# A hybrid decoder layer on eight cores: small constants in one load, gate weights loaded later, and new lengths and delays for the planner

## The chip, the cores and the metric

The kernel runs on the eight cores of one Trainium2 chip. Every core has its own copy of the program and its own half of one sequence of the batch. The metric is the time of the slowest core in microseconds; lower is better. Engine names: PE is TensorE, DVE is VectorE, ACT is ScalarE, POOL is GpSimd, SP is SyncE, which only issues loads and stores.

## The reference

One layer, with a final norm; everything is float32, of shape (4, 4096, 1024):

```
h = RMSNorm(x);  [q | k | v | u | g] = h @ W_in        # 1024 -> 5 x 512
A = DiffAttn(q, k, v) with ALiBi                       # 4 heads, two softmax maps each, causal
u = conv4(u);  R = RG-LRU(u) * gelu(g)                 # sigmoid gates of 8 blocks, scan over time
x = x + concat(A, R) @ W_out
x = x + relu(RMSNorm(x) @ W_up)^2 @ W_down             # 1024 -> 4096 -> 1024
y = RMSNorm(x)
```

## The kernel before

A core computes keys, values and the recurrence for all 4096 positions of its sequence (eight chunks of 512, named c), but queries, gates g, W_out and the MLP only for its own 2048 (every second block of 128). For each chunk there are 16 projection groups: k, v and u four each, q and g two each. A group is eight matmuls of 512 columns (q and g: sixteen of 256) into one of three PSUM banks F; it is cut into halves a and b. The attention of chunk c is a list of score units (544 in all): four score matmuls S<-QP,K (L765), an exponential on ACT (L882, L886), four value matmuls O<-V,PT (L786). The recurrence has gate matmuls of 512 columns F<-UCB,wgate_b (L716), a convolution on DVE (L1053), a scan, and square roots and gelu on ACT in one block per chunk (L869, L871). The MLP runs in two halves f, with weight sets WS loaded by POOL, 18 sets in all; the buffers of the chunks' weights have to be free before. The sum of squares of a norm is sixteen matmuls against ones (L648), its broadcast a matmul F<-D,ones_f (L680).

In the start SP loads chunk 0 of x (into RI), the K weights (into K), chunk 1 of x (into LM) and the V weights (into V), two halves each; then q weights once chunk 0 is read (into RI again), and u and g weights once chunk 1 is read and squared. Casts of weights with the norm's gain (L820, L984, L1285) go round DVE, ACT and POOL by row block: 0, 3, 6 on DVE, 1, 4, 7 on ACT, 2, 5 on POOL. They read the gain in the tile `pv`, and so wait for the constants. ACT issues the loads of the constants: `pv` (all vectors), `idb` (identity and mask, bf16), `BT` (ALiBi biases), `v1sb` (a column of ones). All four count on one semaphore `d_const`.

The order of the work is made at build time. `make_plan` lists every item with its engine, length, priority and what it waits for, and `Plan.run` plays the list through: each engine takes the ready item of the lowest priority number, and a follower on another engine becomes ready `LAT` after its predecessor's end. The resulting order of each engine is the order of its instructions in the program, with waits on semaphores between engines; nothing is reordered at run time. Where the plan has PE idle for over 1 us ahead of a group, it puts fillers there (L664, matmuls against ones, `(gap - 0.5) / 0.06` of them), which run ahead of the group's own waits; 170 more stand at the very start (L793).

Of the kernel before, what the change touches and what calls it, by code (L numbers as in the profile page):

```python
# [10 lines left out]
BF = mybir.dt.bfloat16  # L11
# [14 lines left out]
NPC = 58 + 256  # L26
# [42 lines left out]
class Plan:  # L69
# [9 lines left out]
    def run(self):  # L79
# [44 lines left out]
        while events:  # L124
# [3 lines left out]
            if what == "end":  # L128
# [3 lines left out]
                if it[5]:  # L132
                    seq += 1
                    events.append((now + LAT, seq, "free", self.bank[it[5]]))
                busy[it[0]] = False
                for u in followers.get(k, []):
                    missing[u] -= 1
                    if missing[u] == 0:
                        seq += 1
                        lat = LAT  # L140
# [23 lines left out]
LAT = 0.15  # L164
# [34 lines left out]
def make_plan():  # L199
# [40 lines left out]
    for c in range(NC):  # L240
# [7 lines left out]
        group(("st", c), 1.0, 2, [("sq", c, 0)], [("sq", c, 1)])  # L248
# [3 lines left out]
        group(("bc", c), 1.4, 2, [("d4", c)])  # L252
# [6 lines left out]
        for h in range(4):  # L259
            group(("k", c, h), 1.735, base, sources(c, WK, 0) + (bc if c or h > 1 else []), sources(c, WK, 1))  # L260
            P.add("DVE", ("kev", c, h), 0.61, 0, [fin(("k", c, h)), ("rb", c)] + (casts(WK, WG) if c >= 4 else []),
                  give=("k", c, h))
        for s in range(4):
            group(("v", c, s), 1.735, base + 1, sources(c, WV, 0) + bc, sources(c, WV, 1))
            P.add("ACT" if v_on_act(c) else "DVE", ("vev", c, s), 0.6 if v_on_act(c) else 0.67, 0,
                  [fin(("v", c, s)), ("pw", c)] + (casts(WV) if c >= 4 else []), give=("v", c, s))
        for i in range(2):
            group(("q", c, i), 2.05, base + 2, both(c, WQ) + bc)
            P.add("DVE", ("qev", c, i), 0.61, 0, [fin(("q", c, i)), ("rb", c)], give=("q", c, i))
        for cg in range(4):  # L270
            m = 4 * c + cg
            two = [(mm // 4, mm % 4) for mm in ([m - 2] if m >= 2 else [])]
            group(("u", c, cg), 1.735, base + 3, sources(c, WU, 0) + bc + [("conv",) + t for t in two], sources(c, WU, 1))
# [4 lines left out]
            P.add("DVE", ("conv", c, cg), 2.3, 1, [("tap", c, cg)])  # L278
            P.add("POOL", ("ucb", c, cg), 1.2, 0.5, [("conv", c, cg)] + [fin(("z",) + t + (1,)) for t in two])
            for w in range(2):  # L280
                old = (([("sc", c - 1, cg)] if w == 0 else [("mx", c - 1), ("car", c - 1)]) if c else casts(WQ))
                group(("z", c, cg, w), 0.23, 2, [("ucb", c, cg)] + old)
# [5 lines left out]
            P.add("DVE", ("sc", c, cg), 1.55, 1.1, [("bx", c, cg)] + ([("car", c - 1)] if c else [("fl", 0)]))  # L288
        if c == 0:
            P.add("DVE", ("fl", 0), 0.15, 1, [("W", 0, cg) for cg in range(4)])  # L290
        for i in range(2):
            group(("g", c, i), 2.05, base + 4, both(c, WG) + bc + ([("mx", c - 1)] if c else []))
            P.add("DVE", ("gev", c, i), 0.61, 0, [fin(("g", c, i)), ("rb", c)] + ([("mx", c - 1)] if c else []),
                  give=("g", c, i))
        P.add("ACT", ("sg", c), 6.6, 1.6, [("W", c, cg) for cg in range(4)] + [("gev", c, i) for i in range(2)])
# [4 lines left out]
    P.add("POOL", ("vone", 0), 1.0, -0.5, casts(WV) + [("places", 0)])  # L300
# [6 lines left out]
    for i in range(4 * NC):  # L307
# [6 lines left out]
        group(("tp", i), 0.15, 2, [("ab", i)])  # L314
# [24 lines left out]
    for f in range(2):  # L339
        for tt in range(2):  # L340
# [4 lines left out]
            for n in range(8):  # L345
                g = ("wo", f, tt, n)
                group(g, 1.735, 200 + 100 * f, slices(9 * f) + mixed)
                P.add("DVE", ("woe", f, tt, n), 0.61, 0, [fin(g), ("xrd", f, tt)], give=g)
                P.add("POOL", ("hm", f, tt, n), 0.85, 1, [("woe", f, tt, n)])
        for k in range(4):  # L350
            Su, Sd = 9 * f + 1 + 2 * k, 9 * f + 2 + 2 * k
            for tt in range(2):
                for n in range(8):
# [4 lines left out]
                    group(g, 1.735, 200 + 100 * f + 10 * (2 * k + 1) + tt, slices(Su) +  # L358
# [5 lines left out]
                for n in range(8):  # L364
                    g = ("dn", f, k, tt, n)
                    group(g, 1.735, 200 + 100 * f + 10 * (2 * k + 2) + tt, slices(Sd) +
# [3 lines left out]
        for w in range(2):  # L370
            for tt in range(2):
# [5 lines left out]
                group(("mst", f, w, tt), 1.0, 2, [("sx", f, w, tt, 0)], [("sx", f, w, tt, 1)])  # L377
# [4 lines left out]
                group(("mbc", f, w, tt), 1.4, 2, [("md4", f, w, tt)])  # L382
# [40 lines left out]
def build_program(debug=False):  # L423
# [9 lines left out]
    pvec = din("pvec", [128, NPC])  # L433
    wgate = din("wgate", [128, 8, 128])
    cbf = din("cbf", [128, 256], BF)
    btab = din("btab", [128, 128])
    v1 = din("v1", [128, 4], BF)
# [10 lines left out]
    with ExitStack() as es:  # L448
# [7 lines left out]
        pv = sb("pv", [128, NPC])  # L456
        idb = sb("idb", [128, 256], BF)
# [3 lines left out]
        BT = sb("BT", [128, 128])  # L461
        v1sb = sb("v1sb", [128, 4], BF)
# [340 lines left out]
        def act_program(e):  # L803
            w = Lane(e)
            e.dma_start(out=pv[:], in_=pvec[:, :]).then_inc(d_const, 16)
            e.dma_start(out=idb[:], in_=cbf[:, :]).then_inc(d_const, 16)
            e.dma_start(out=BT[:], in_=btab[:, :]).then_inc(d_const, 16)
            e.dma_start(out=v1sb[:], in_=v1[:, :]).then_inc(d_const, 16)
            def constants():
                w.wait_ge(d_const, 64)  # L810
# [141 lines left out]
        def dve_program(e):  # L952
# [9 lines left out]
            def constants():  # L962
                w.wait_ge(d_const, 64)
# [284 lines left out]
        def pool_program(e):  # L1248
# [13 lines left out]
            def places():  # L1262
# [5 lines left out]
                e.dma_start(out=wgate_b[:], in_=wgate[:, :, :]).then_inc(d_gate, 16)  # L1268
# [7 lines left out]
            def late_ones():  # L1276
                casts_done(w, WV)
                w.wait_ge(d_const, 64)
                e.tensor_copy(out=V[:, 0, :, 128:129], in_=v1sb[:].unsqueeze(2))
                e.memset(V[:, 16:32, :, 128:129], 1.0).then_inc(s_cpool, 1)  # L1280

            def weight(g, c8):
                w.wait_ge(d_const, 64)
# [270 lines left out]
```

## Time and profile before

| | us |
|---|---|
| median of 3 runs | 1145.17 (1143.22 to 1145.25) |
| the profiled execution | 1144.09 |
| its span, slowest core (core 2) | 1143.0 |
| spans of the eight cores | 1135.0 to 1143.0 |
| busy in the span: PE, DVE, ACT, POOL | 1071.8, 592.5, 622.2, 276.1 |

The busy time of PE counts matmuls that are pipelined, so 94% busy is not 94% of its peak. The time of an execution is that of its span and about a microsecond around it. In the profile a name such as WIN or F stands for all its buffers.

### The profile page before, as it was taken

How to read it: one execution, taken by the hardware profiler on the slowest of the kernel's cores; microseconds unless marked ns; L12 is line 12 of the kernel's file. 1: busy time of each engine (PE TensorE's matmuls, PEld its weight loads, DVE VectorE, ACT ScalarE, POOL GpSimd, SP SyncE). 2: the span in 40 equal slices, each digit the busy share in tenths (PEclk: the TensorE clock that was granted, in tenths of full speed). 3: DMA queues.
4: the chain of work that ended last, by engine and by line, in shares of the span. 5: the costliest groups of instructions: out<-in, count | busy, mean ns of one | idle time of the engine just before them, and what ended most of it. 6: DMA issues, size and time to landing. Idle time of an engine off the chain costs nothing.

```text
span 1143.0 us, 25178 instructions; the slowest of 8 cores (1135.0 to 1143.0 us)
## 1 busy us (share of the span) xinstructions
PE 1071.8 (94%) x8915; PEld 657.7 (58%) x9043; DVE 592.5 (52%) x1147; ACT 622.2 (54%) x924; POOL 276.1 (24%) x358
## 2 busy tenths in 40 slices
PE   6988888899999999999799999999999999999995
PEld 6555557577767677787677544444444444444443
DVE  2586878766665566546422444334437343344335
ACT  2548688699997989989888412121222221111221
POOL 3244555444352333313311100000003200000000
PEclk9998999999999999999899999999999999999998
DMA  9811010120020200043400653333337333333303
GB/s 272 264 19 20 13 27 14 25 39 2 2 38 2 39 2 2 2 76 75 149 2 2 186 109 74 74 74 74 74 74 213 84 73 75 74 74 74 74 1 147
DMA packets 11497, 77.67 MB, mean 68 GB/s; under 512 B 1392, under 2 KB 1776, under 8 KB 3440
## 3 DMA queue, kind: packets, MB, share of 16 engines
q0 software_dynamic: 7056, 44.31, 20.3%
q1 hardware_dynamic: 3744, 31.46, 7.8%
q8 instruction: 76, 1.25, 0.4%
q14 instruction: 45, 0.37, 0.1%
q10 hardware_dynamic: 576, 0.29, 0.1%
HBM read 111.97 MB, written 8.39 MB: 105 GB/s over the span
## 4 chain that ended last, share of the span: by engine, by line
PE 76%; DVE 10%; issue 7%; POOL 2%; ACT 2%; DMA 2%; DVEq 0%; ACTq 0%; POOLq 0%
PE F L655 51%; PE O L786 10%; PE S L765 9%; PE F L710 4%; DVE UC L1053 3%; DMA v1sb<-v 2%; PE F L648 1%; POOL UC L1301 1%; DVE OC L1105 1%; DVE K L1189 1%; PE F L716 1%; DVE UB L1043 1%; DVE JK L1119 0%; PE S L768 0%; DVE RI L1076 0%
## 5 line engine op out<-in xcount | busy, mean ns | idle before, releaser
L886 ACT ACTIVATE PT<-S,BT 128x512 bf16<-128x512 f32 x512 | 323.7, 698 | 47.4 <-PE S L765 37.9
L786 PE MATMUL O<-V,PT 128*128 128x129 bf16 x2176 | 212.6, 221 | 17.7 <-ACT PT L886 4.8
L765 PE MATMUL S<-QP,K 128*128 128x128 bf16 x2176 | 210.3, 220 | 3.6 <-ACT PT L886 1.6
L786 PEld LDWEIGHTS O<-V,PT 128*128 128x128 bf16 x2176 | 149.4, 98 | 63.4 <-issue 35.9
L922 ACT ACTIVATE AM<-R 128x512 bf16<-128x512 f32 x64 | 40.2, 629 | 238.2 <-DVE R L1157 238.2
L1157 DVE SCALAR_TENSOR_TENSOR R<-F,RBM 128x512 f32<-128x512 f32 x128 | 88.3, 691 | 130.7 <-PE F L655 128.6
L765 PEld LDWEIGHTS S<-QP,K 128*128 128x128 bf16 x2176 | 146.4, 98 | 16.4 <-issue 4.7
L655 PE MATMUL F<-AM,WS 128*128 128x512 bf16 x613 | 150.2, 379 | 4.1 <-DVE K L1165 1.0
L655 PE MATMUL F<-LM,WS 128*128 128x512 bf16 x624 | 153.1, 379 | 0.9
L655 PE MATMUL F<-X,WIN 128*128 128x512 bf16 x478 | 121.9, 382 | 9.2 <-POOL WIN L1285 6.3
L655 PE MATMUL F<-HM,WS 128*128 128x512 bf16 x502 | 112.1, 379 | 0.9 <-DVE X L1147 0.4
L655 PE MATMUL F<-V,WS 128*128 128x512 bf16 x503 | 110.7, 379 | 0.5
L1355 POOL DMA_DIRECT2D WS<-wml x36 | 19.8, 552 | 360.3 <-PE F L655 306.5
L655 PEld LDWEIGHTS F<-AM,WS 128*128 128x128 bf16 x640 | 61.2, 98 | 76.9 <-issue 8.7
L655 PEld LDWEIGHTS F<-LM,WS 128*128 128x128 bf16 x640 | 61.5, 98 | 70.9
L1053 DVE SCALAR_TENSOR_TENSOR UC<-UB,pv,UC 128x512 f32<-128x512 f32 x96 | 81.7, 853 | 24.9 <-POOL UC L1301 17.4
L655 PEld LDWEIGHTS F<-HM,WS 128*128 128x128 bf16 x512 | 50.0, 98 | 61.1 <-issue 1.6
L655 PEld LDWEIGHTS F<-V,WS 128*128 128x128 bf16 x512 | 50.1, 98 | 60.4 <-issue 0.6
L922 ACT ACTIVATE LM<-R 128x512 bf16<-128x512 f32 x64 | 40.2, 630 | 70.2 <-DVE R L1157 70.2
L1165 DVE TENSOR_TENSOR K<-F,K 128x512 f32<-128x512 f32 x64 | 44.2, 691 | 61.6 <-PE F L655 57.7
L1165 DVE TENSOR_TENSOR X<-F,X 128x512 f32<-128x512 f32 x64 | 44.2, 691 | 60.0 <-PE F L655 55.4
L655 PEld LDWEIGHTS F<-X,WIN 128*128 128x128 bf16 x512 | 46.5, 98 | 49.3 <-issue 12.1
(124 smaller groups left out, 1229.9 us busy)
## 6 DMA issues: line engine op xcount, KB each, us to landing
WS<-wml POOLq DMA_DIRECT2D x36, 1024.0 KB, 12.9
X<-xb POOLq DMA_DIRECT2D x12, 512.0 KB, 7.2
K<-win SPq DMA_DIRECT2D x4, 1024.0 KB, 16.3
X<-xo SPq DMA_DIRECT2D x2, 2048.0 KB, 13.6
K<-xo SPq DMA_DIRECT2D x2, 2048.0 KB, 18.1
yT<-X SPq DMA_DIRECT2D x4, 1024.0 KB, 7.0
yT<-K SPq DMA_DIRECT2D x4, 1024.0 KB, 3.9
RI<-xb SPq DMA_DIRECT2D x2, 1024.0 KB, 11.1
```

The costliest lines, as they stand in the source:

```text
L648: ins = e.matmul(B[:, s:s + 1], lhsT=src[:, c0 + c, s * 128:(s + 1) * 128], rhs=ones_bf[:, 0:1], start=(half == "a" and s == 0 and c == 0) ...
L655: ins = e.matmul(B, lhsT=lhs(c), rhs=rhs(c), start=(c == 0), stop=(c == 7))
L710: ins = e.matmul(B[:, y * 256:(y + 1) * 256], lhsT=WIN[wi][:, j, b0:b0 + 128], rhs=own(XC[:, j, :]), start=(j == 0), stop=(j == 7))
L716: ins = e.matmul(B[:], lhsT=wgate_b[:, 2 * cg + v, :], rhs=UCB[cg % 2][:], start=True, stop=True)
L765: ins = e.matmul(B[:, c0:c0 + 128], lhsT=kT, rhs=Qp[:, q0:q0 + 128], start=(x == 0 and m == 0), stop=(x == 1 and m == 1 and not is_diag(n)))
L786: ins = e.matmul(O[:, m, o0:o0 + 129], lhsT=Pt[:, p0:p0 + 128], rhs=V[:, kb, h, :], start=(u == 0 and x == 0), stop=(x == 1 and is_diag(n)))
L886: ins = e.activation(out=Pt[:], in_=B[:], func=AF.Exp, bias=BT[:, col:col + 1], scale=0.125)
L922: e.activation(out=act_place(f, n, tt), in_=R[q % NR][:], func=AF.Square).then_inc(s_upa, 1)
L1053: ins = e.scalar_tensor_tensor(out=o[:], in0=u[:, 1 + k:513 + k], scalar=pcol(PC_CW + cg * 4 + k), in1=o[:], op0=ALU.mult, op1=ALU.add)
L1157: e.scalar_tensor_tensor(out=R[q % NR][:], in0=F[bank["up", f, k, tt, n]][:], scalar=0.0, in1=RBM[tt][:], op0=ALU.max, op1=ALU.mult).then_ ...
L1165: e.tensor_tensor(out=X1[f][:, tt, n, :], in0=F[bank["dn", f, k, tt, n]][:], in1=X1[f][:, tt, n, :], op=ALU.add).then_inc(s_dne, 1)
L1355: e.dma_start(out=WS[Sx % 2][:, 4 * part:4 * part + 4, :], in_=wml[Sx % 9][:, 4 * part:4 * part + 4, :]).then_inc(d_ws[Sx % 2], 16)
```

## The change

Three edits. First, the four constant tensors come as one DRAM tensor `consts` of 572 float32 columns in one load; `pv`, `idb`, `BT` and `v1sb` become slices of its tile `CST`, and waits on `d_const` wait for 16. Second, POOL issues the load of the gate weights `wgate` in `late_ones`, behind the V casts, not at the start. Third, the planner's one delay becomes a table by the engine that hands over, and some 25 lengths are changed. These are representative lines; among the other lengths are q 2.05 to 1.75 as for g, the MLP's groups 1.735 to 1.727, its sums `mst` and broadcasts `mbc` like `st` and `bc`, conv 2.3 to 2.5, sc 1.55 to 1.42, z 0.23 to 0.217, tp 0.15 to 0.12 and vone 1.0 to 1.6.

```
-LAT = 0.15
+LAT = {"PE": 0.24, "ACT": 0.2, "DVE": 0.16, "POOL": 0.2, "SP": 0.1, "DQ": 0.1}
...
-                        lat = LAT
+                        lat = LAT[it[0]]
                         if items[u][0] == it[0]:
                             lat = 0.0 if u[0] == k[0] else 0.06
...
-        group(("st", c), 1.0, 2, [("sq", c, 0)], [("sq", c, 1)])
+        group(("st", c), 0.82, 2, [("sq", c, 0)], [("sq", c, 1)])
...
-        group(("bc", c), 1.4, 2, [("d4", c)])
+        group(("bc", c), 0.88, 2, [("d4", c)])
...
-            group(("g", c, i), 2.05, base + 4, both(c, WG) + bc + ([("mx", c - 1)] if c else []))
+            group(("g", c, i), 1.75, base + 4, both(c, WG) + bc + ([("mx", c - 1)] if c else []))
...
-        P.add("ACT", ("sg", c), 6.6, 1.6, [("W", c, cg) for cg in range(4)] + [("gev", c, i) for i in range(2)])
+        P.add("ACT", ("sg", c), 6.9, 1.6, [("W", c, cg) for cg in range(4)] + [("gev", c, i) for i in range(2)])
...
-        pv = sb("pv", [128, NPC])
-        idb = sb("idb", [128, 256], BF)
+        CST = sb("CST", [128, NPC + 258])
+        pv, BT = CST[:, 0:NPC], CST[:, NPC + 128:NPC + 256]
+        idb, v1sb = CST[:, NPC:NPC + 128].bitcast(BF), CST[:, NPC + 256:NPC + 258].bitcast(BF)
...
-            e.dma_start(out=pv[:], in_=pvec[:, :]).then_inc(d_const, 16)
-            e.dma_start(out=idb[:], in_=cbf[:, :]).then_inc(d_const, 16)
-            e.dma_start(out=BT[:], in_=btab[:, :]).then_inc(d_const, 16)
-            e.dma_start(out=v1sb[:], in_=v1[:, :]).then_inc(d_const, 16)
+            e.dma_start(out=CST[:], in_=consts[:, :]).then_inc(d_const, 16)
             def constants():
-                w.wait_ge(d_const, 64)
+                w.wait_ge(d_const, 16)
...
-                e.dma_start(out=wgate_b[:], in_=wgate[:, :, :]).then_inc(d_gate, 16)
                 for i in range(NQP):
                     ins = e.memset(QP[i][:], 0.0)
...
             def late_ones():
                 casts_done(w, WV)
-                w.wait_ge(d_const, 64)
-                e.tensor_copy(out=V[:, 0, :, 128:129], in_=v1sb[:].unsqueeze(2))
+                e.dma_start(out=wgate_b[:], in_=wgate[:, :, :]).then_inc(d_gate, 16)
+                w.wait_ge(d_const, 16)
+                e.tensor_copy(out=V[:, 0, :, 128:129], in_=v1sb.unsqueeze(2))
```

The new plan moves instructions on every engine. Three places follow; lines of the changed file are numbered three to six lower.

PE in the start, from the second sum of squares of chunk 0 to the first attention scores. F<-X,WIN with 512 columns is k (and u later), F<-WIN,X is v, 256 columns is q. Before:

```order
L648 MATMUL F<-ones_bf,SQ 128x1 x16
L664 MATMUL F<-ones_bf 128x128 x16
L655 MATMUL F<-WIN,X 128x512 x24
L680 MATMUL F<-D,ones_f 128x512
L655 MATMUL F<-WIN,X 128x512 x4
L655 MATMUL F<-X,WIN 128x512 x4
L655 MATMUL F<-WIN,X 128x512 x4
L655 MATMUL F<-X,WIN 128x512 x4
L710 MATMUL F<-X,WIN 128x256 x32
L655 MATMUL F<-X,WIN 128x512 x4
L765 MATMUL S<-QP,K 128x128 x4
```

And of the change, the same place:

```order
L645 MATMUL F<-ones_bf,SQ 128x1 x16
L661 MATMUL F<-ones_bf 128x128 x36
L652 MATMUL F<-WIN,X 128x512 x4
L677 MATMUL F<-D,ones_f 128x512
L652 MATMUL F<-WIN,X 128x512 x28
L652 MATMUL F<-X,WIN 128x512 x16
L707 MATMUL F<-X,WIN 128x256 x32
L652 MATMUL F<-X,WIN 128x512 x8
L762 MATMUL S<-QP,K 128x128 x4
```

There are 20 more fillers ahead of the v groups, the broadcast of chunk 1 stands 20 matmuls earlier, and 8 more k matmuls of chunk 1 stand ahead of q.

POOL in the start, from the casts of x and K weights on, with the issue of the gate load. RS is the root of the norm; V<-v1sb and V<-CST is the column of ones. Before:

```order
L1285 TENSOR_SCALAR WIN<-K,pv 128x512 x2
L1260 CAST X<-LM 128x512 x2
L1285 TENSOR_SCALAR WIN<-V,pv 128x512
L1291 TENSOR_TENSOR RS<-SM,mhalf 128x4
L1285 TENSOR_SCALAR WIN<-V,pv 128x512
L1279 COPY V<-v1sb 128x4
L1280 MEMSET V 128x64
L1285 TENSOR_SCALAR WIN<-RI,pv 128x512 x2
```

And of the change, the same place:

```order
L1279 TENSOR_SCALAR WIN<-K,CST 128x512 x2
L1254 CAST X<-LM 128x512 x2
L1285 TENSOR_TENSOR RS<-SM,mhalf 128x4
L1279 TENSOR_SCALAR WIN<-V,CST 128x512 x2
L1271 DMA wgate_b<-wgate 128x1024
L1273 COPY V<-CST 128x4
L1274 MEMSET V 128x64
L1279 TENSOR_SCALAR WIN<-RI,CST 128x512 x2
```

The root of chunk 1 moved ahead of both V casts, and the gate load, which stood ahead of everything here, moved behind them.

PE at its first MLP matmuls, F<-AM,WS and F<-LM,WS (W_out of the first half). Before, this is at row 1174 of 1642, after the scores of 424 units:

```order
L765 MATMUL S<-QP,K 128x128 x4
L716 MATMUL F<-UCB,wgate_b 128x512
L655 MATMUL F<-AM,WS 128x512 x4
L765 MATMUL S<-QP,K 128x128 x4
L786 MATMUL O<-V,PT 128x129 x4
L765 MATMUL S<-QP,K 128x128 x4
```

And of the change, at row 1059 of 1665, after the scores of 370 units:

```order
L762 MATMUL S<-QP,K 128x128 x4
L652 MATMUL F<-AM,WS 128x512 x4
L762 MATMUL S<-QP,K 128x128 x4
L652 MATMUL F<-LM,WS 128x512 x4
L762 MATMUL S<-QP,K 128x128 x4
L783 MATMUL O<-V,PT 128x129 x4
L713 MATMUL F<-UCB,wgate_b 128x512
```

The projections of the last chunks and with them the MLP moved forward against the attention. From here to the last O matmul there stand 232 MLP matmuls, 124 before; behind ACT's last block of square roots there are 169 score units, 117 before. Fillers on PE (without the 170 at the start) are 313, 233 before.

## Rows read from the trace of the kernel before

**Rows 1.** The page, part 4: share of the span by engine along the chain.

```profile
PE 76%; DVE 10%; issue 7%; POOL 2%; ACT 2%; DMA 2%; DVEq 0%; ACTq 0%; POOLq 0%
```

**Rows 2.** Stages: length; PE, PEld, DVE, ACT, POOL busy; granted clock, DMA share, GB/s.

```profile
0.00:60.00 60.00, 49.19 (x495) 34.80 (x500) 24.02 (x59) 25.54 (x36) 17.40 (x35) 0.94 0.82 255
60.00:230.00 170.00, 146.58 (x1363) 98.24 (x1383) 132.21 (x286) 123.54 (x177) 85.71 (x103) 0.97 0.11 20
230.00:540.00 310.00, 300.55 (x3514) 229.44 (x3553) 189.74 (x408) 281.82 (x440) 111.56 (x140) 1.00 0.14 26
540.00:580.00 40.00, 33.02 (x404) 26.91 (x405) 13.82 (x24) 35.16 (x53) 12.58 (x10) 0.91 0.30 107
640.00:1104.00 464.00, 458.39 (x2234) 210.92 (x2277) 194.32 (x290) 100.98 (x143) 34.78 (x52) 1.00 0.42 90
```

**Rows 3.** DMA issues of the whole span: count, KB each, median us to landing.

```profile
pv<-pvec ACTq DMA_DIRECT2D x1, 157.0 KB, 8.7
BT<-btab ACTq DMA_DIRECT2D x1, 64.0 KB, 16.7
v1sb<-v ACTq DMA_DIRECT2D x1, 1.0 KB, 19.4
wgate_b<-wgate POOLq DMA_DIRECT2D x1, 256.0 KB, 13.6
WS<-wml POOLq DMA_DIRECT2D x36, 1024.0 KB, 12.9
```

**Rows 4.** The chain in order of time: start us, us, what.

```profile
2.47 19.37 DMA v1sb<-v
```

**Rows 5.** In order of time, 15 to 31 us: start, us, instruction, [idle before it].

```profile
15.19 1.91 ACT L833 ACTIVATE SQ<-RI 128x2048 bf16<-128x2048 f32 x1 [2.29 <-DMA RI<-xb]
21.98 0.20 ACT L812 ACTIVATE c<-pv 128x4 f32<-128x4 f32 x1 [4.88 <-DMA v1sb<-v]
25.98 1.48 PE L655 MATMUL F<-X,WIN 128*128 128x512 bf16 x3 [6.33 <-POOL WIN L1285]
28.97 6.09 PE L655 MATMUL F<-X,WIN 128*128 128x512 bf16 x24
```

**Rows 6.** Two stretches of 10 us, columns as in rows 2.

```profile
20.00:30.00 10.00, 4.02 (x8) 1.68 (x10) 3.87 (x12) 3.27 (x8) 4.23 (x5) 0.68 1.00 346
90.00:100.00 10.00, 8.75 (x49) 5.06 (x48) 2.40 (x5) 8.71 (x10) 2.90 (x5) 0.66 0.01 2
```

**Rows 7.** SP issues of 2.6 to 3.6, 6 to 7, 17.6 to 19 us.

```profile
K<-win SPq DMA_DIRECT2D x1, 1024.0 KB, 19.2
V<-win SPq DMA_DIRECT2D x1, 1024.0 KB, 28.9
RI<-win SPq DMA_DIRECT2D x1, 1024.0 KB, 23.3
```

**Rows 8.** In order of time, 35 to 45 us, as rows 5.

```profile
35.54 1.91 ACT L833 ACTIVATE SQ<-LM 128x2048 bf16<-128x2048 f32 x1 [3.87 <-PE F L648]
37.35 1.93 ACT L820 ACTIVATE WIN<-V,pv 128x512 bf16<-128x512 f32 x3
39.81 5.12 PE L655 MATMUL F<-WIN,X 128*128 128x512 bf16 x23 [0.76 <-ACT WIN L820]
```

**Rows 9.** In order of time, SP, 37 us.

```profile
37.52 0.81 SPq L1412 DMA_DIRECT2D LM<-win  x2
```

**Rows 10.** In order of time, PE, the first gate matmul.

```profile
65.87 0.38 PE L716 MATMUL F<-UCB,wgate_b 128*128 128x512 bf16 x1
```

**Rows 11.** In order of time, PE, q groups of one chunk.

```profile
149.12 3.65 PE L710 MATMUL F<-X,WIN 128*128 128x256 bf16 x32 [0.63 <-ACT RI L858]
```

**Rows 12.** In order of time, PE, fillers of the tail.

```profile
1125.56 2.45 PE L664 MATMUL F<-ones_bf 128*128 128x128 bf16 x41
```

**Rows 13.** Waits of PE, 60 to 230 us: total, times, longest.

```profile
PE F L722 <- DVE AB L1133: 3.2, 3, 1.4
```

**Rows 14.** The page, part 5: exponentials of the scores.

```profile
L886 ACT ACTIVATE PT<-S,BT 128x512 bf16<-128x512 f32 x512 | 323.7, 698 | 47.4 <-PE S L765 37.9
```

## What I expect, and why

> **What bounds the kernel now.** I read the chain of the page first, then the table by stage, then the opening in order of time, and last the waits of TensorE (PE). PE is 76% of the chain that ended last [rows 1]; what can be won is therefore mostly time in which it stands. By stage [rows 2] that is 10.8 us in the first 60 (60.00 less 49.19 busy), 23.4 from 60 to 230, 9.4 from 230 to 540 and 7.0 from 540 to 580. The MLP, 640 to 1104, is a closed stream of matmuls (5.6 us of standing in 464) and can give next to nothing; the reader should look at the start and at 60 to 230.
>
> In the start, ScalarE issues four loads of constants, and every reader waits for all four. The first, third and last land 8.7, 16.7 and 19.4 us after their issue [rows 3]; the last, of 1 KB, so lands at 2.47 + 19.37 = 21.84 us, and the chain has exactly this piece [rows 4]. ScalarE's second squaring ended at 15.19 + 1.91 = 17.10, so it stood 4.88 us. From the landing to the first projection matmul at 25.98 the constants, POOL's root and the weight casts pass, 4.1 us [rows 5]. PE stood 6.3 us before that matmul, and its granted clock from 20 to 30 us is 0.68 of full speed, a mix of the two levels 1.2 and 2.4 GHz [rows 6]. Behind the constants the weights are waiting their turn: the second half of K lands about 22 (19.2 us after an issue near 3), the second half of V about 34.8 (28.9 us after an issue near 5.9) [rows 7].
>
> **The change, part by part.**
>
> *One load.* It has 128 rows of 2,288 bytes, 286 KB in place of 157 + 64 + 64 + 1. Its landing is bounded by pv's, 157 KB in as many rows (issued near 1.1, 9.8 us), and by that of the third load, which ends the first 285 KB (issued near 2.0, 18.7) [rows 3]. I take 10 to 15, since the last of the four shows that rows cost, not bytes alone: 1 KB in 128 rows came 3.1 us behind the 64 KB before it (21.84 less 18.7). With anything below 17.1 ScalarE comes to its constants without a wait, its two squarings being ahead of them before and after. So they start at 17.1 instead of 21.98, −4.9 us; with 18.7 it would be −3.3.
>
> *What that shift meets.* First K matmuls: 25.98 less 4.8, 21.2. The run of 24 matmuls needs the second half of K, 22, and two casts of ScalarE on it, 1.3 us (three take 1.93 [rows 8]): 23.5, where it started at 28.97. PE's fillers now end near 20 and the stand before the first matmul is about 1 us, so I expect full clock: three matmuls took 1.48 us and the run of 24 took 6.09 [rows 5], against 5.12 for 23 in a later run [rows 8], 0.22 each; that is 0.8 + 0.8 = 1.6 us to be given back. Then V decides: its second half lands at 34.8, less what the gate weights no longer take ahead of it (256 KB at this stretch's 255 GB/s [rows 2], 1.0 us), so 33.8; two casts, 1.3 us, end at 35.1. Before, the V matmuls started at 39.81, held by ScalarE's casts from 37.35, themselves behind a squaring from 35.54 [rows 8]. So −4.7 us there.
>
> The new order of PE puts 28 V matmuls behind the broadcast, then 16 K matmuls of chunk 1, then q; what stood behind q now stands ahead of it and fills the same time. The loads of the u and g weights went out at 37.52 and later, behind that squaring [rows 9]; they go out some 6 us earlier but queue behind the q weights, so they come 2 to 3 us earlier, and the u matmuls, behind q, can bear that. I take **−4.5 us** for the start; bounds −3.0 (the load at 18.7, the late weights limit) and −6.0 (the clock given back too).
>
> *Gate weights later.* Their load is now issued by POOL behind the V casts, near 36. Queued behind the issue are the column of ones, which only the first O matmul needs, behind the q groups, and two q casts; these wait for q weights landing near 41 (23.3 us after an issue near 17.7) [rows 7], which covers the issue: 0, and without this cover no more than one POOL instruction of its kind, under 1 us. The load landed 13.6 us after its issue [rows 3], so at 50; its first reader is the gate matmul at 65.87 [rows 10], now near 61. The cover is 11 us.
>
> At this place a rule of the Trainium skill speaks against the change. The MLP weights, 1 MB each and issued by POOL too, land in 12.9 us at the median over 36 loads, with VectorE at work [rows 3], so no row shows a load starved by VectorE. "SBUF — State Buffer", section "SBUF: two separate sides", says that GpSimd writes the descriptors of the loads that it issues, and is locked out of the shared port while VectorE runs an operation in a two-port mode, so that the load seems blocked. By the rows the sum is 0; by that rule the load would be late, and every microsecond beyond 11 would count. It is the last of the rivals.
>
> *The plan.* The order of every engine is made by a list scheduler at build time, from lengths and a hand-over delay. Far off were the lengths of a q or g group (2.05, now 1.75; the trace has 32 matmuls, two groups, in 3.65 us [rows 11]), of the sum of squares (1.0 to 0.82) and of the broadcast (1.4 to 0.88). In each chunk PE's work was overstated by 4 x 0.30 + 0.18 + 0.52 = 1.9 us, so the plan saw groups end later than they do. The new order does the late chunks' projections earlier: 232 instead of 124 MLP matmuls stand ahead of the last O. No work is added but fillers, 233 to 313 at 0.06 us (41 take 2.45 [rows 12]): 4.8 us if nothing covered them. They stand where the plan sees a gap: 20 more before the V matmuls, which wait for V weights, the others in chunk 0 and 27 new ones ahead of the MLP's second up part. These 27 uncovered are 1.6 us.
>
> How long the new order stands no row says; so bounds. Gain: a fifth of the 23.4 + 9.4 + 7.0 us, 8 us. Loss: also 8, all the new fillers uncovered and 3 us of standing. The nearest row is the largest of PE's waits of 60 to 230, on VectorE's AB: 3.2 us in three pieces of at most 1.4 [rows 13]. Many small waits on a hand-over are the kind that a truer delay moves work into, but each is small. I take **−1.5 us**, an estimate between those ends.
>
> Sum: −4.5 − 1.5 = −6.0. The profiled execution took 1144.09 us around a span of 1143.0, so it would be 1138.1; the median of the runs is 1145.17, 1.1 above it, so 1139.2. I say 1139.
>
> **The rivals.**
>
> *The new order gives much:* −4.5 − 8 from 1145.17, 1132.7. For it: the many small stands, and a granted clock of 0.66 at 90 to 100 us [rows 6], where full speed alone is worth 3.4 us. Against: in 60 to 230 VectorE is busy 132 of 170 us [rows 2], so in places it is the limit.
>
> *The start gives nothing:* the one load lands no earlier than the four did, or the late weights pin everything, 1144 to 1145. Against: V weights land at 34.8 and their matmuls start at 39.81, so loads are not what is late now.
>
> *Slower: ScalarE bounds the late attention.* With projections done ahead, 169 of the 544 score tiles stand behind ScalarE's last square roots, 117 before. Each costs it 698 ns [rows 14], so 52 more are 36 us. If they meet what 540 to 580 shows, where nothing else is ready for PE, PE stands 7.0 of 40 us at a clock of 0.91 [rows 2]: 17.5% + 9% of 36 us, 9.6 us, hence 1148.8. It decides from 31 us (45 tiles) on, which eat the 6.0 won and 2.3 more. Against: the order has 108 more MLP matmuls (23 us) for that stretch.
>
> *Gate weights late,* by the rule above: they would have to land at 66 instead of 50 to cost 5 us, 1144. No row speaks for it.
>
> **How the numbers follow.** Forecast 0.50 (its own range 1136 to 1142); order gives much 0.20; start gives nothing 0.15; slower 0.12; gate weights late 0.03. A measurement of this kernel tells about 0.2%, 2.3 us, from no change. Faster by more: the first two and a little of the rest, 0.72. Within: 0.15. Slower: 0.13. The range runs from beyond the second case to just short of the slow one: 1130 to 1147.
>
> **What would show it.** One load landing before 17.1 and no stand of ScalarE ahead of its constants; K matmuls from 21 to 22, V matmuls from 33 to 36; a clock near 1.0 at 20 to 30 us; a gate matmul that no load holds up. PE's standing of 60 to 230 at 19 to 24 us means that the plan did little, below 15 is the second case. The prediction is wrong if PE stands over 12 us between the last square roots and the end of attention, or if the V matmuls start near 39 again.

## The result

The changed kernel is faster by 1.4%: the ratio of its time to that of the kernel before is 0.9859, 95% interval 0.9834 to 0.9884, so 16 us (13 to 19) off 1144. Three of its six executions had one die at a lower clock and are left out, here and in all ratios below; the other three took 1125.86, 1127.54 and 1130.65 us. The profiled execution is the 1130.65 one, with a span of 1129.6 us; it stands 13.4 us below the profiled one of before.

The prediction said 1139, with 1130 to 1147. It had the direction, and missed the size by nearly three times.

First the stages of the profile after, with the columns of [rows 2]. These rows, like those of before, are of the slowest core (core 5 here, core 2 before). Where it matters, medians over the eight cores of the same execution are given beside them, since one core alone can mislead, as will be seen.

```profile
0.00:60.00 60.00, 54.82 (x566) 37.72 (x566) 30.11 (x66) 29.79 (x41) 20.83 (x39) 1.00 0.80 255
60.00:230.00 170.00, 149.99 (x1440) 102.27 (x1438) 132.56 (x289) 126.12 (x183) 82.33 (x101) 0.97 0.12 20
230.00:540.00 310.00, 293.68 (x3389) 224.35 (x3388) 195.73 (x393) 273.60 (x418) 118.35 (x145) 0.98 0.18 39
540.00:580.00 40.00, 39.91 (x490) 29.51 (x488) 14.62 (x42) 33.99 (x51) 9.41 (x13) 1.00 0.01 2
640.00:1104.00 464.00, 461.69 (x2375) 214.88 (x2373) 195.07 (x297) 100.34 (x141) 35.90 (x52) 1.00 0.40 87
```

TensorE (PE) is busy 54.82 of the first 60 us, where it was 49.19 [rows 2]. 540 to 580, which stood 7.0 us, is full. But 230 to 540 now stands 16.3 us where it stood 9.4 (medians over the eight cores: 13.1 and 9.4): the hole has moved there (below). The profile of before lacks 128 of PE's matmul records, so its busy times are a little too low; weight loads are all there, and the table of the experiments counts by them.

Then the opening, in order of time, which answers to [rows 5] and [rows 8]. Columns: start, length, instruction, and in brackets the idle time of its engine and what ended it.

```profile
14.05 1.91 ACT L827 ACTIVATE SQ<-RI 128x2048 bf16<-128x2048 f32 x1 [1.44 <-DMA RI<-xb]
15.87 0.19 ACT L806 ACTIVATE c<-CST 128x4 f32<-128x4 f32 x1
16.51 2.17 PE L661 MATMUL F<-ones_bf 128*128 128x128 bf16 x36
19.09 1.02 PE L652 MATMUL F<-X,WIN 128*128 128x512 bf16 x4 [0.41 <-POOL WIN L1279]
20.21 1.33 ACT L814 ACTIVATE WIN<-K,CST 128x512 bf16<-128x512 f32 x2 [2.14 <-DMA K<-win]
20.81 5.46 PE L652 MATMUL F<-X,WIN 128*128 128x512 bf16 x24
...
29.42 0.72 ACT L814 ACTIVATE WIN<-V,CST 128x512 bf16<-128x512 f32 x1 [0.73 <-DMA V<-win]
31.78 1.02 PE L652 MATMUL F<-WIN,X 128*128 128x512 bf16 x4 [0.38 <-POOL WIN L1279]
32.67 1.33 ACT L814 ACTIVATE WIN<-V,CST 128x512 bf16<-128x512 f32 x2 [2.53 <-DMA V<-win]
33.49 6.21 PE L652 MATMUL F<-WIN,X 128*128 128x512 bf16 x28
34.69 0.76 POOL L1271 DMA_DIRECT2D wgate_b<-wgate  x1 [0.96 <-ACT WIN L814]
39.54 3.62 PE L652 MATMUL F<-X,WIN 128*128 128x512 bf16 x16
42.99 3.66 PE L707 MATMUL F<-X,WIN 128*128 128x256 bf16 x32
```

ScalarE (ACT) reaches its constants at 15.87 us without a wait, 6.1 us earlier than before, and now it is the weights that it waits for: 2.14 us for K's second half, 2.53 us for V's. The first K matmul starts at 19.09 (25.98 before), the run of V matmuls at 33.49, behind four at 31.78 (39.81 before). Two loads in the list of issues (count, KB each, us to landing), beside [rows 3]:

```profile
CST<-consts ACTq DMA_DIRECT2D x1, 286.0 KB, 8.5
wgate_b<-wgate POOLq DMA_DIRECT2D x1, 256.0 KB, 10.2
```

The one load of 286 KB lands as fast as `pv`'s 157 KB did. The gate weights, issued at 34.69, are there at 44.9; their first reader is at 58.2.

And the place where PE still stands, the columns of [rows 2] and then the waits of PE from 230 to 540 us:

```profile
500.00:520.00 20.00, 14.48 (x170) 12.13 (x168) 8.23 (x8) 18.86 (x27) 9.29 (x6) 0.83 0.04 8
520.00:540.00 20.00, 15.52 (x184) 12.66 (x182) 5.47 (x17) 13.10 (x23) 2.72 (x4) 0.83 0.62 212
```

```profile
PE O L783 <- ACT PT L880: 5.6, 2, 5.5
PE O L783 <- issue: 3.8, 1, 3.8
```

Ten of these 40 us are standing on this core (3.6 to 10.0 on the eight, median 6.8), and the granted clock is 0.83, between its two levels. The 5.5 us are ScalarE's last block of square roots and gelu; behind it only attention is ready for PE, until the residual of the first MLP part has landed.

### The profile page after: what moved, and what is told of

It is laid out like the page before. It is cut to its first block, busy times and chain, and to the rows that moved or that the text cites. A ratio compares the mean times of both kernels' runs of the same rounds, so it can differ in the third digit from the quotient of the medians.

```text
span 1129.6 us, 25463 instructions; the slowest of 8 cores (1117.5 to 1129.6 us)
## 1 busy us (share of the span) xinstructions
PE 1073.7 (95%) x9123; PEld 663.0 (59%) x9123; DVE 598.1 (53%) x1147; ACT 622.3 (55%) x924; POOL 273.5 (24%) x358
## 3 DMA queue, kind: packets, MB, share of 16 engines
q8 instruction: 76, 1.25, 0.4%
## 4 chain that ended last, share of the span: by engine, by line
PE 74%; DVE 10%; DMA 6%; issue 6%; ACT 3%; POOL 1%; DVEq 0%; SPq 0%; ACTq 0%; POOLq 0%
PE F L652 50%; PE O L783 9%; PE S L762 8%; DMA X<-xb 3%; PE F L707 2%; DVE UC L1047 2%; DMA LM<-xb 2%; DMA LM<-win 2%; DVE OC L1099 1%; PE F L645 1%; DVE JK L1113 1%; DVE UB L1037 1%; PE F L713 1%; ACT SQ L827 1%; PE F L681 1%
## 5 line engine op out<-in xcount | busy, mean ns | idle before, releaser
L880 ACT ACTIVATE PT<-S,CST 128x512 bf16<-128x512 f32 x512 | 325.6, 696 | 48.6 <-PE S L762 46.0
L783 PEld LDWEIGHTS O<-V,PT 128*128 128x128 bf16 x2176 | 153.8, 99 | 61.5 <-issue 28.7
L652 PE MATMUL F<-AM,WS 128*128 128x512 bf16 x640 | 155.0, 380 | 1.7 <-DVE X L1159 1.2
L652 PE MATMUL F<-X,WIN 128*128 128x512 bf16 x512 | 128.4, 381 | 4.1 <-DVE K L1002 2.1
L652 PE MATMUL F<-HM,WS 128*128 128x512 bf16 x512 | 115.6, 379 | 0.0
L1047 DVE SCALAR_TENSOR_TENSOR UC<-UB,CST,UC 128x512 f32<-128x512 f32 x96 | 80.2, 836 | 17.2 <-POOL UC L1295 9.8
## 6 DMA issues: line engine op xcount, KB each, us to landing
X<-xo SPq DMA_DIRECT2D x2, 2048.0 KB, 15.4
```

The lines of the kernel that those rows point to most:

```text
L652: ins = e.matmul(B, lhsT=lhs(c), rhs=rhs(c), start=(c == 0), stop=(c == 7))
L783: ins = e.matmul(O[:, m, o0:o0 + 129], lhsT=Pt[:, p0:p0 + 128], rhs=V[:, kb, h, :], start=(u == 0 and x == 0), stop=(x == 1 and is_diag(n)))
L880: ins = e.activation(out=Pt[:], in_=B[:], func=AF.Exp, bias=BT[:, col:col + 1], scale=0.125)
L1047: ins = e.scalar_tensor_tensor(out=o[:], in0=u[:, 1 + k:513 + k], scalar=pcol(PC_CW + cg * 4 + k), in1=o[:], op0=ALU.mult, op1=ALU.add)
```

## The experiments

Every kernel is measured against the kernel before on the same chip. All ratios at a glance; "start" is the one load and the late gate weights, "x 1.1" is the change's table of delays with every entry about a tenth higher:

```
kernel                                       ratio    95% interval
the change: start, delays, lengths           0.9859   0.9834-0.9884
e1   one load only                           0.9951   0.9937-0.9965
e2   start only                              0.9948   0.9936-0.9960
e3   plan only (delays and lengths)          0.9920   0.9906-0.9933
e4   the change + 3 tiny unread loads        0.9866   0.9851-0.9881
e5   start, delays                           0.9879   0.9846-0.9911
e6   start, lengths                          0.9902   0.9872-0.9932
e7   the change, few fillers                 0.9837   0.9783-0.9892
e8   start, q and g lengths only             0.9970   0.9950-0.9990
e9   the change, delays x 0.9                0.9926   0.9901-0.9951
e13  the change, delays x 1.05               0.9805   0.9791-0.9820
e10  the change, delays x 1.1                0.9796   0.9754-0.9838
e14  the change, delays x 1.2                0.9820   0.9805-0.9834
e15  the change, delays x 1.4                0.9799   0.9785-0.9814
e11  the change, one delay of 0.20           0.9872   0.9830-0.9914
e17  start, delays x 1.1, old lengths        0.9872   0.9854-0.9890
e12  the change, residual loads in halves    0.9851   0.9808-0.9893
e16  e10 with residual loads in halves       0.9780   0.9766-0.9795
e18  e15 with residual loads in halves       0.9813   0.9798-0.9829
```

**The start (e1, e2).** e1 is the kernel before with this edit alone (and the slices and waits that go with it); e2 has the late gate load too, as in the change.

```
-            e.dma_start(out=pv[:], in_=pvec[:, :]).then_inc(d_const, 16)
-            e.dma_start(out=idb[:], in_=cbf[:, :]).then_inc(d_const, 16)
-            e.dma_start(out=BT[:], in_=btab[:, :]).then_inc(d_const, 16)
-            e.dma_start(out=v1sb[:], in_=v1[:, :]).then_inc(d_const, 16)
+            e.dma_start(out=CST[:], in_=consts[:, :]).then_inc(d_const, 16)
```

> The kernel before with one change only: the four loads of constants are one. Theory W (only the wait for the last small load goes): the first K matmul moves from 25.98 to about 21, the second halves of K and V land where they did, and the time falls by 4 to 5 us (ratio about 0.996). Theory R (the 384 rows of the three small loads also held up the weight loads that share the DMA engines): the second half of V lands 1 us or more earlier than 34.8, the first V matmuls stand at 34 or earlier, and the time falls by 6 us or more (ratio 0.995 or less).

> One load of constants and the gate weights later, with the old plan. Both theories give 1 us more than the one load alone, since 256 KB leave the front of the queue. If the new plan is worth about half of the 16 us of the change, this kernel stands at a ratio of 0.993; if the start is all of it, at 0.986.

One load is worth 5.6 us (4.0 to 7.2), and with the gate weights 5.9. The traces of e1 and then of e2, in order of time:

```profile
19.91 1.86 PE L651 MATMUL F<-X,WIN 128*128 128x512 bf16 x4
22.54 5.34 PE L651 MATMUL F<-X,WIN 128*128 128x512 bf16 x24
30.29 0.69 POOL L1278 TENSOR_SCALAR WIN<-V,CST 128x512 bf16<-128x512 f32 x1 [2.58 <-DMA V<-win]
32.42 5.34 PE L651 MATMUL F<-WIN,X 128*128 128x512 bf16 x24 [0.55 <-DVE WIN L977]
```

```profile
19.27 1.02 PE L651 MATMUL F<-X,WIN 128*128 128x512 bf16 x4 [0.63 <-POOL WIN L1278]
20.99 5.34 PE L651 MATMUL F<-X,WIN 128*128 128x512 bf16 x24
29.21 0.69 POOL L1278 TENSOR_SCALAR WIN<-V,CST 128x512 bf16<-128x512 f32 x1 [2.52 <-DMA V<-win]
```

In e1, V's first half is there at 30.3 instead of 31.6, and the V matmuls start 7.4 us earlier, at 32.42. The 1.3 us compare two single cores: the medians over eight are 30.7 and 31.4, and the cores of before lie between 30.4 and 33.0. In e2 it is there at 29.2 (median 29.1): the 256 KB of gate weights cost the loads behind them 1.1 us on these cores and 1.6 by the medians, where their size over the bandwidth said 1.0, but the end of the program does not show it. e1 also has four matmuls at the lower clock here (1.86 us against 1.02), as on two more of its eight cores; no core of e2 has.

**Rows or the wait (e4).** The changed kernel with this behind its one load:

```
+            for i in range(3):
+                e.dma_start(out=W[:, 0, 4 * i:4 * i + 2].bitcast(BF), in_=tiny[:, :]).then_inc(d_tiny, 16)
```

> The changed kernel with three extra loads of 1 KB in 128 rows each, issued by ScalarE right behind the one load and read by nobody (POOL waits for them long after they land). Theory W: nothing waits for them, so the time is that of the changed kernel (ratio 0.986). Theory R: their rows hold up the weight loads; the second half of V lands 1 us or more later than in the changed kernel (32.6), and the time is 1 to 2 us above it (ratio 0.987 to 0.988).

0.9866 against 0.9859: nothing. The loads themselves and the V weights in its trace:

```profile
W<-tiny ACTq DMA_DIRECT2D x3, 1.0 KB, 14.8
```

```profile
29.34 0.72 ACT L818 ACTIVATE WIN<-V,CST 128x512 bf16<-128x512 f32 x1 [0.88 <-DMA V<-win]
32.95 1.33 ACT L818 ACTIVATE WIN<-V,CST 128x512 bf16<-128x512 f32 x2 [2.89 <-DMA V<-win]
```

V's halves are there at 29.34 and 32.95, where the changed kernel had 29.42 and 32.67 (medians over eight cores: 29.3 and 32.3 in both). The tiny loads, issued from 1.5 to 3.9 us, take 14.8 us to land, so that a reader at 15.75, when this kernel asks for its constants, would still wait; the big loads beside them lose nothing that can be told. So theory R falls for rows of 8 bytes, and the wait alone can account for the gain of e1 (4 to 5 us expected, 5.6 measured). Two of the three loads that e1 removed had rows of 512 bytes, though; that these cost the big loads up to the 0.7 us by which V's first half came earlier is not excluded.

**The plan alone (e3).** The kernel before with the new `LAT` and the new lengths.

> Only the planner's delays and lengths change; constants and gate weights load as before. Theory additive: the plan alone gives what the whole change gave less the start, 6 to 9 us (ratio 0.992 to 0.995), with the start of the trace as before (first K matmul near 26). Theory of interplay (the plan places work where it fits only if the start is early): under 3 us, ratio 0.997 or more.

9.2 us (7.7 to 10.8). 0.9948 x 0.9920 is 0.9868: the two halves of the change add up to it. e3 has the start as before (first K matmul at 25.52). Where the plan wins is seen if one counts, for each stage, the time that PE's matmuls need when they follow one another without a wait at the full clock: its weight loads by form, times 0.2155 us for 512 columns (the 16 at 39.54 above, up to 42.99), 0.108 for 256, 0.056 for 128 and the attention's, 0.43 for a broadcast in float32, 0.025 for the sums of squares, fillers nothing. What is left of the stage is lost to waits, clock and fillers. In us, medians over the eight cores:

```
stage       before   e2 start   e3 plan   the change   e9 x0.9   e10 x1.1
0:60          30.8     25.4       31.3       24.4        23.8      24.0
60:100         9.4     11.0        7.4        7.0         7.8       6.9
100:230       23.6     23.2       25.6       26.7        28.4      23.9
230:480       20.2     20.4       15.8       13.9        17.6      13.0
480:640       20.5     20.5       16.8       16.9        18.1      16.1
640:1090       7.0      7.0        8.2        8.0         7.1       7.2
sum          111.5    107.5      105.1       96.9       102.8      91.1
```

From before to the change the typical core saves 6.3 us in 230 to 480, 3.6 in 480 to 640 and 2.4 in 60 to 100, and gives 3.1 back in 100 to 230; e3 alone does much the same. None of it is clock: from 60 to 640 us it is 0.99 to 1.00 on the cores of before and 0.98 to 0.99 on those of the change. The 0.66 of [rows 6] at 90 to 100 us stands on the profiled core 2 alone; its seven neighbours in that execution have 1.00 there, core 4 too, which stood longer (2.48 us against 1.25). In the change six of eight cores have 0.66 or 0.83 at 80 to 90 us. Core 4 of before, 90 to 100, then core 0 of the change, 80 to 90:

```profile
90.00:100.00 10.00, 7.52 (x76) 4.98 (x77) 4.81 (x11) 8.74 (x11) 3.01 (x6) 1.00 0.01 2
```

```profile
80.00:90.00 10.00, 8.11 (x94) 7.07 (x92) 4.67 (x11) 5.91 (x10) 1.88 (x4) 0.66 0.01 2
```

And only about half of it is standing. From 60 to 640 us the typical core loses 74.7 us before and 66.0 in the change (e3: 67.0), but it stands 37.1 and 32.8 (e3: 33.0). The other half of the gain lies in time that the profile counts as busy. How a wait can hide there is seen at 501 us of the change:

```profile
501.03 0.39 PE L783 MATMUL O<-V,PT 128*128 128x129 bf16 x4
501.25 0.39 PE L762 MATMUL S<-QP,K 128*128 128x128 bf16 x4
501.48 0.39 PE L783 MATMUL O<-V,PT 128*128 128x129 bf16 x4
```

Four attention matmuls are recorded with 0.39 us, and the next four start after 0.22. So a wait of up to 0.17 us behind such a group does not appear as standing. That the plan wins by taking such small waits away fits these numbers; it is argued here and not shown.

**Delays or lengths (e5, e6, e8).** e5 is e2 with the new `LAT`, e6 is e2 with the new lengths, e8 is e2 with two of them, q and g:

```
-            group(("q", c, i), 2.05, base + 2, both(c, WQ) + bc)
+            group(("q", c, i), 1.75, base + 2, both(c, WQ) + bc)
...
```

> The new start with the new hand-over delays, but the old lengths. The start alone stands at a ratio of 0.995 and the whole change at 0.986, so the plan is worth 9 to 10 us. Theory delay (a truer hand-over makes the plan start other work instead of waiting): this kernel holds at least two thirds of it, ratio 0.989 or less. Theory lengths: the delays alone give under 3 us, ratio 0.993 or more. In TensorE's order 184 MLP matmuls stand ahead of the last O, against 124 and 232.

> The new start with the new lengths, but the old delay of 0.15 for all. Theory lengths: ratio 0.989 or less. Theory delay: 0.993 or more; with 136 MLP matmuls ahead of the last O it would then look like the start alone. If the two parts add, this and the delays alone share 9 to 10 us.

> The new start and of the plan only the length of a q and g group, 2.05 to 1.75, with everything else old. If the overstated q and g groups were the fault of the old plan, as the prediction put it, this gives half of the plan's 9 to 10 us or more, ratio 0.991 or less. If not, it stays at the start's 0.995.

On top of the start the delays are worth 7.9 us (0.9948 to 0.9879) and the lengths 5.3; together 10.2. Neither reaches the whole, and with q and g alone the kernel stands at 0.9970, no better than the start alone and perhaps 2.5 us worse (the intervals just overlap). Of the lengths that I had named as the fault of the old plan, q and g are not it; those of the sum of squares and the broadcast were not run alone.

**Fillers (e7).** The changed kernel without 87 of its fillers:

```
+    for k in (('F', ('z', 0, 2, 0), 'ab'), ('F', ('q', 2, 1), 'a'), ('F', ('up', 1, 0, 0, 0), 'a')):
+        P.fill.pop(k, None)
+    P.fill['F', ('v', 0, 0), 'a'] = 16
```

> The changed kernel without its new fillers: none ahead of the gate group in chunk 0 (30), the q group of chunk 2 (10) and the MLP's second up part (27), and 16 instead of 36 ahead of the V groups. Theory clock (the fillers keep the granted clock up in 60 to 100 us, which was 0.66 over 90 to 100 before): the clock falls there and 2 us or more are lost. Theory order (the order alone did it): within 1 us of the changed kernel, perhaps 1 us faster, since the 27 fillers of 1.67 us stood behind a wait of their own.

No difference that can be told, though the interval is wide (from 3.8 us slower to 8.7 us faster than 0.9859). The clock at 90 to 100 us stays at 1.00 on all eight cores, so the new fillers do not keep it there, and nothing shows that they cost the 1.6 us that I feared.

**Truth, margin or luck (e9, e10, e11, e13, e14, e15, e17).** All but e17 are the changed kernel with another line, for e10:

```
-LAT = {"PE": 0.24, "ACT": 0.2, "DVE": 0.16, "POOL": 0.2, "SP": 0.1, "DQ": 0.1}
+LAT = {"PE": 0.26, "ACT": 0.22, "DVE": 0.18, "POOL": 0.22, "SP": 0.11, "DQ": 0.11}
```

> The changed kernel with every hand-over delay of its table a tenth lower (0.22, 0.18, 0.14, 0.18, 0.09, 0.09). Theory truth (the plan is better because its numbers are nearer to the chip's): a tenth more or less still leaves it near, ratio 0.985 to 0.988, and the half hour of work behind the last square roots changes little. Theory luck (a list plan moves by several microseconds for any small change of its numbers): the ratio lies anywhere from 0.982 to 0.993, and the three kernels of this kind differ from each other by 4 us or more.

> Every delay about a tenth higher (0.26, 0.22, 0.18, 0.22, 0.11, 0.11). Theory truth: ratio 0.985 to 0.988. Theory luck: anywhere from 0.982 to 0.993.

> One delay of 0.20 for every engine with the new lengths. If it matters that each engine has its own delay, this loses a good part of the plan's 9 us, ratio 0.989 or more; if only the size mattered (0.15 was too short), ratio 0.985 to 0.988.

> Every delay 5% above the change's table. Theory trend (a longer delay in the plan leaves more room for late hand-overs): between the change's ratio of 0.986 and the 0.980 of a tenth more, so 0.983. Theory scatter: anywhere from 0.979 to 0.993, most likely outside 0.982 to 0.985.

> Every delay 20% above the table. Theory trend: 0.980 or less. Theory scatter: anywhere from 0.979 to 0.993.

> Every delay 40% above the table (TensorE's 0.34). Theory trend: 0.980 or less, or turning back by no more than 2 us. Theory scatter: anywhere from 0.979 to 0.993.

> The new start, delays a tenth above the table, but the old lengths. With the new lengths this stood at a ratio of 0.980; with the old lengths and the table's own delays at 0.988. If the delays alone make the gain: 0.980 to 0.983. If true lengths are needed too: 0.986 or more.

(The "half hour of work" in the first of these is a slip for the stretch of work.) The theory of truth fails: a tenth less loses 7.7 us against the change and 5% more wins 6. The theory of luck in its plain form fails too: the four plans from x 1.05 to x 1.4 lie within 0.9796 to 0.9820, 3 us, all below the change and far below x 0.9. (x 1.05 came out below the 0.983 that I had expected of a trend.) What fits is a rise that ends in a plateau, with a scatter of 1 to 3 us on it. A reason may be that a plan with somewhat long delays keeps its order when hand-overs come late; the delays that the chip really has were not measured, so this is not shown. It is not smooth below the table: 0.15 for all (e6, 0.9902) and x 0.9 (0.9926) are in no order. Old lengths with long delays stand at 0.9872, as with the table's own delays (0.9879), so the plateau needs the lengths too. (e17 ran on a chip on which the kernel before takes 1151 us and not 1144; by the cores of its die 0, on which the kernel before takes as long as elsewhere, it stands at 0.986.) One delay of 0.20 for all (0.9872) is within the interval of the change. That each engine has its own was not shown to matter.

Two rows show one place where the shorter delays lose, 140 to 180 us in e9 and in e10:

```profile
140.00:180.00 40.00, 33.30 (x342) 24.15 (x345) 28.37 (x47) 31.69 (x45) 19.90 (x19) 0.91 0.07 14
```

```profile
140.00:180.00 40.00, 36.92 (x410) 26.33 (x410) 28.93 (x61) 37.65 (x55) 20.90 (x23) 1.00 0.12 17
```

PE is busy 33.30 against 36.92 us, and in that stretch it also ran at 0.91 of its clock. The other cores of e9 stand 5.8 to 6.1 us there at 0.96 to 1.00, those of e10 1.8 to 3.7 at 1.00.

**The hole behind the last square roots (e12, e16, e18).** The residual loads, 2 MB each and two at once, cut into halves, each issued when the one before has landed (the additions of the second half wait for the second load):

```
...
-                    e.dma_start(out=X1[f][:, tt], in_=xo[f, tt]).then_inc(d_xr[2 * f + tt], 16)
+                    for q in range(2):
+                        e.dma_start(out=X1[f][:, tt, 4 * q:4 * q + 4], in_=xo[f, tt][:, 4 * q:4 * q + 4]).then_inc(d_xr[2 * f + tt], 16)
+                        w.wait_ge(d_xr[2 * f + tt], 16 * (q + 1))
```

> The changed kernel with the residual loads of the two MLP parts each cut into two halves and issued one after the other's landing, so that the first half comes early. In the changed kernel TensorE stood and ran at a lower clock between 500 and 540 us, while the first residual tile took 13.3 us from its issue at 518.14. If the hole is made by that wait, the first W_out evictions come 6 to 8 us earlier and the time falls by 2 to 4 us more, ratio 0.983; if ScalarE's block of square roots and gelu makes it, it stays at 0.986.

> Delays a tenth above the table and the residual loads in halves, one after the other. With a tenth more alone the ratio was 0.980. If the halves shorten TensorE's hole behind the last square roots, 1 to 3 us more, ratio 0.978; if that hole is set by ScalarE, 0.980 as before.

> Delays 40% above the table (0.980 alone) with the residual loads in halves. If the halves are worth 2 us on any good plan: 0.978; if the 0.978 of the last kernel was scatter of its plan: 0.980.

The issues of the changed kernel and of e12 (count, KB each, us to landing):

```profile
X<-xo SPq DMA_DIRECT2D x2, 2048.0 KB, 15.4
```

```profile
X<-xo SPq DMA_DIRECT2D x4, 1024.0 KB, 5.3
```

And the first additions of the residual, in the changed kernel and in e12:

```profile
531.44 1.89 DVE L1141 TENSOR_TENSOR X<-F,X 128x512 f32<-128x512 f32 x3 [6.94 <-DMA X<-xo]
```

```profile
525.03 1.88 DVE L1141 TENSOR_TENSOR X<-F,X 128x512 f32<-128x512 f32 x3
```

They come 6.4 us earlier on these cores, as expected, and from 520 to 540 us PE stands 0.7 us, not 4.5:

```profile
520.00:540.00 20.00, 19.26 (x261) 15.24 (x259) 6.93 (x20) 19.13 (x33) 4.10 (x6) 1.00 0.63 208
```

Yet the time did not fall by 2 us: 0.9851, inside the change's interval. The eight cores say why little was to be had. The 4.5 us are the worst core of the change; the others stand 0.0 to 2.4 us from 520 to 540, median 1.0 (e12: 0.2). The first addition came 8.2 to 13.3 us after the issue in the change and 6.2 to 6.6 in e12. The hole that all cores share is the one before it, 3.6 to 6.3 us from 500 to 520, behind the square roots, and the halves do not touch it (4.0 to 6.1 in e12). With the delays of e10 there is hardly a hole to shorten: 0.7 to 2.3 us there, and 0.0 to 1.5 from 520 to 540.

On the plan of e10 the halves seemed worth 1.8 us (0.9780, whose interval lies inside that of 0.9796). On that of e15 they seemed to cost 1.6 (0.9813), but e18 ran on the chip of e17 and e15 did not. By the slowest core of die 0, where the kernel before takes 1143 us on both chips, e18 took 1118.5 us and e15 1119.6, so no loss is shown. Whether the halves win is open. e16 at 0.9780 (median 1119.04 us) is the fastest kernel of the study, 9 us below the change, nearly all of it from the delays.

## Why the prediction was wrong, step by step

- *The one load lands before ScalarE asks for it.* Right, and so is the price of the wait. I took 10 to 15 us for the landing, from the rows of the small loads; it was 9.6 (1.05 + 8.5). ScalarE did not wait.
- *Constants at 17.1.* They started at 15.87, because chunk 0's second half of x was there earlier (squaring from 14.05, not 15.19). The gate weights that no longer ran ahead made that room: the medians over eight cores are 15.0 before, 15.2 in e1, 14.2 in e2 and 13.5 in the change. I had given this to V alone and held the other loads as fixed.
- *K at 21.2, run at 23.5; V at 35.1.* They were 19.09, 20.81 and 33.49 (with four V matmuls at 31.78 ahead). The chain and its order were right (ScalarE does wait for the second halves), the sizes 1.6 to 2.7 us short.
- *Start −4.5.* Measured −5.9 (−4.6 to −7.3): short by 1.4.
- *Gate weights later, 0 and 1 us of bandwidth.* V's first half came 1.1 us earlier from e1 to e2 (1.6 by the medians), the time moved by 0.3 us, less than its interval, and no reader waited for the gate weights. The rule of the Trainium skill, "SBUF — State Buffer", section "SBUF: two separate sides", speaks of a load issued by GpSimd that starves while VectorE runs two-port operations. The trace tests it only weakly: while this load of the change was on its way (34.7 to 44.9 us) VectorE was busy 4.13 of 10.2 us, before (1.7 to 15.3 us) 1.67 of 13.6. The load took 10.2 us against 13.6, so nothing of a starved load is seen.
- *The plan −1.5, bounds −8 and +8.* **This step failed.** It measured −9.2 (−7.7 to −10.8), beyond the bound, which the interval just takes in. I took PE's standing for all that a plan can win, a fifth of it as the bound. Most of the gain came from 230 to 640 us, where I expected little, and only about half of what the plan won was standing (37.1 to 32.8 us of the typical core from 60 to 640, where the loss went from 74.7 to 66.0). The rest sits in time that the profile counts as busy, and which waits it is stays open. The clock is not it.
- *The sign for it.* I had written that 19 to 24 us of standing from 60 to 230 would mean that the plan did little. It was 20.0, and the plan did much: standing in that stage was no measure of it.
- *The cause of the plan's fault, overstated groups.* Wrong for q and g, the largest: alone they give nothing (0.9970 against the start's 0.9948). The delays are the larger part (7.9 us on top of the start), and the lengths as a whole pay 5.3.
- *27 fillers uncovered, 1.6 us.* Not seen (e7).
- *Rival "the new order gives much", 0.20.* By its size this is what happened: −4.5 − 8 gave 1132.7, and both terms were still too small; measured from 1144 it is 1128. Of its two reasons, the clock of 0.66 at 90 to 100 us was one core's, and the many small stands are about half of the gain; that its size came near is in part luck.
- *Rival "ScalarE bounds the late attention", 0.12.* Its mechanism is there and its price is not. From 500 to 540 PE stands 10.0 us at a clock of 0.83, more than the 7.0 at 0.91 of 540 to 580 before (medians over eight cores: 6.8 and 4.4); but 540 to 580, where the 108 MLP matmuls more can stand in, is full: it stands 0.1 us. In the table 480 to 640 loses 16.9 us against 20.5.
- *The range* ended at 1130 because I took the bound of the plan from a share of the standing time. A bound has to be taken from all that an order can move: 60 to 640 us lost 74.7 us on the typical core before, where the standing that I counted was 40.

## What to carry to other kernels

One reader's wait for several loads costs what the slowest costs, however small it is; put small constants into one load. In this planned order, delays 5 to 40% above the table did better than the table, and 10% below it did worse. Try neighbours of the numbers before believing that a plan is good, since one plan's time says little about its numbers. A busy engine can still be waiting between its instructions: compare its busy time with what its work needs at the rate of a closed stream, and price a re-planned order by that and not by its standing alone. Before a row of the slowest core becomes a reason, look whether its neighbours show it too: here a clock of 0.66 on one core of eight looked like a cause.

## What the runs showed of the hardware

- A load of 286 KB in 128 rows landed in 8.2 to 9.0 us (e1, the change, e4), one of 157 KB in 8.7, and a load of 1 KB behind others on the same queue in 14.8 to 19.4. Three loads of 1 KB in 128 rows did not slow the megabyte loads beside them (e4).
- Two loads of 2 MB issued together: the first was used 8.2 to 13.3 us after the issue on the eight cores of the change (13.3 on the profiled one, 15.4 the median landing of its two). Of four loads of 1 MB, each issued when the one before had landed, the first was used after 6.2 to 6.6 us (e12).
- The granted clock from 500 to 520 us was 0.83 on all eight cores of the change, which stood 3.6 to 6.3 us there, and 1.00 on all eight of before, which stood 0.4 to 0.6. A little standing does not always cost it: at 90 to 100 us before, one core that stood 1.25 us had 0.66, and another that stood 2.48 us had 1.00.
- Four attention matmuls have records of 0.39 us and can follow one another every 0.22 us (501 us of the change), so PE can be counted as busy while it waits.
